# Part of the RWKV and sparse-attention preparation placed inside the even input projection

## What was changed

The order of the groups becomes index queries, misc, index weights, k, da (the first factors of decay and rate lora), r, v, q_b, gate; it was index queries, misc, index weights, r, k, v, q_b, da, gate. The jobs "norm" (sum of the squares of the scaled keys), "decay" and "rate" (second factors of the loras) and "expand" (the inverse norm spread over its heads) enter the projection's list, and the work on ScalarE, GpSimd and VectorE that belongs to them goes with them. The products of the rates and keys move from VectorE to GpSimd. The masks are made by GpSimd in the projection. The projection has two raw weight buffers where there were three; the scratch of the norm lies in the tile of W. The score jobs start with the group da, which is group 6 as k was; the 12 pairs then spread over da, r, v and three of four parts of q_b. The preparation keeps the key and value products, the gate's second factor (its weights are loaded in this stage), the bonus, the reciprocals and their products, and the zero rows. The warm-up matmuls at its start are gone.

```diff
-    w = SplitWeights(nc, c, ctx)
+    hT = SplitNorm(c, ctx, m.W)
+    w = SplitWeights(nc, c, ctx, raw=2)
...
-              + columns("r", A_WIDTH) + columns("k", A_WIDTH) + columns("v", A_WIDTH) + columns("qb", B_WIDTH)
-              + [("da", 0, GC, [P]), ("gate", 0, GC, [P])])
+              + columns("k", A_WIDTH) + [("da", 0, GC, [P])] + columns("r", A_WIDTH) + columns("v", A_WIDTH)
+              + columns("qb", B_WIDTH) + [("gate", 0, GC, [P])])
-    FIRST_R, FIRST_K = 4, 6
+    FIRST_K, DA, FIRST_R, FIRST_V = 4, 6, 7, 9
...
-            if g >= FIRST_K and pairs:
+            if g >= DA and pairs:
...
+        elif g == DA:
+            jobs += [("norm", 0, 0)]
+        elif g == FIRST_R:
+            jobs += [(kind, 0, f) for f in range(FT) for kind in ("decay", "rate")]
+        elif g == FIRST_R + 1:
+            jobs += [("expand", 0, f) for f in range(FT)]
...
+                elif kind == "norm":
+                    pe.wait_ge(sel_made, 1)
+                    for i in range(FT):
+                        pe.wait_ge(sq_done, i + 1)
+                        last = nc.tensor.matmul(out[0:A_HEADS, :], sel[:, i, :], temp[:, i, :],
+                                                start=i == 0, stop=i == FT - 1)
...
+                elif kind == "norm":
+                    act.wait_ge(late_in, 16 * 8)
+                    act.wait_ge(raw_read, FT)
+                    for i in range(FT):
+                        A_(temp[:, i, :], K[:, i, :], ACT.Square, scale=vec[:, 2, i:i + 1]).then_inc(sq_done, 1)
...
+                if (kind, g, f) == ("project", FIRST_R, 1):
+                    act.wait_ge(clamped, 1)
+                    A_(norm[:, :], norm[:, :], ACT.Sqrt).then_inc(root, 1)
+                elif (kind, g, f) == ("project", FIRST_R + 1, 0):
+                    A_(m.W[:, :, :], m.W[:, :, :], ACT.Exp, scale=-DECAY).then_inc(decays, 1)
+                elif (kind, g, f) == ("project", FIRST_V + 1, 0):
...
+                        A_(temp[:, i, :], m.rate[:, i, :], ACT.Identity, scale=vec[:, 3, i:i + 1],
+                           bias=less_ka[:, i:i + 1]).then_inc(factor_done, 1)
...
+            for f in range(FT):
+                pool.wait_ge(kk_done, f + 1)
+                G_.tensor_tensor(m.rate[:, f, :], m.rate[:, f, :], m.kk[:, f, :], ALU.mult).then_inc(rated, 1)
+                pool.wait_ge(factor_done, FT)
+            for f in range(FT):
+                G_.tensor_tensor(K[:, f, :], K[:, f, :], temp[:, f, :], ALU.mult).then_inc(km_done, 1)
...
+                    elif (g, f) == (FIRST_V, 0):
+                        dve.wait_ge(cleared, 1)
+                        dve.wait_ge(decays, 1)
...
+                        link(V_.tensor_tensor_scan(W, W, temp.rearrange("p f n -> p (f n)"), 0.0, ALU.mult, ALU.add))
+                        dve.sem_inc(W_done, 1)
...
 mixers_prepare, sync:
+            sp.dma_start(g2[:, :], prm["g2"]).then_inc(g2_in, 16)
             sp.wait_ge(zeroed, 1)
             sp.dma_start(c.xrows.rearrange("(e r) n -> r e n", r=CAP)[0:MB, :, :],
...
 mixers_prepare, gpsimd:
             G_.memset(zero[:, :], 0.0).then_inc(zeroed, 1)
-            pool.wait_ge(W_done, 1)
             for f in range(FT):
...
                 pool.wait_ge(inv_done, f + 1)
                 G_.tensor_tensor(m.kmod[:, f, :], m.kmod[:, f, :], inv[:, f, :], ALU.mult)
...
 rwkv_chunks, gpsimd:
-            for i, (cmp, sign, chan) in enumerate(((ALU.is_gt, -1.0, -1), (ALU.is_gt, -1.0, 1),
-                                                   (ALU.is_gt, 1.0, -1), (ALU.is_ge, 1.0, -1))):
-                link(G_.memset(wide[:, i, :], sign))
...
             link(G_.memset(S[:, :, :], 0.0))
```

More of the change, by code:

```diff
@@ L1016, in __init__ @@
         self.high, self.low = (c.sb(n, [P, KD, T + 1], F32R, ctx=ctx) for n in ("hT_high", "hT_low"))
-        self.full = [c.sb(f"hT_full{i}", [P, T], ctx=scratch) for i in range(2)]
-        self.cut = [c.sb(f"hT_cut{i}", [P, T], ctx=scratch) for i in range(2)]
+        self.full = [scratch[:, i, :] for i in range(2)]
+        self.cut = [scratch[:, 2 + i, :] for i in range(2)]
         self.evacuated, self.masked = c.sem("hT_evacuated"), c.sem("hT_masked")
@@ L1390, in even_project @@
     gki = c.sb("ki_gain", [P, 1], ctx=ctx)
-    raw = [xn[:, i, 0:T + 1] for i in range(2)]
+    flat = xn[:, 0:2, :].rearrange("p t n -> p (t n)")
+    raw = [flat[:, i * (T + 1):(i + 1) * (T + 1)] for i in range(2)]
+    selT = flat[0:A_HEADS, 2 * (T + 1):2 * (T + 1) + FT * P].rearrange("h (f n) -> h f n", f=FT)
+    temp = xn[:, 2:4, :].rearrange("p t (a n) -> p (t a) n", a=2)
+    norm = m.wiT
+    sel = c.sb("select", [P, FT, A_HEADS], ctx=ctx)
+    less_ka = c.sb("less_ka", [P, FT], ctx=ctx)
+    R, K, V = m.rkv
+    vec = m.vec
+    mask_wide, masks_made = rl[:, :, 0:P], c.sem("masks_made")
     own, prm_in, late_in, gains_in = c.sem("dve_own"), c.sem("prm_in"), c.sem("late_in"), c.sem("gains_in")
@@ L1513, in _ @@
                     last = nc.tensor.matmul(out[:, :], (c.headones, c.ones)[g][:, :], squares[:, g, :],
+                                            start=True, stop=True)
+                elif kind == "norm":
[4 more added lines that the diff above has]
+                                                start=i == 0, stop=i == FT - 1)
+                elif kind == "expand":
+                    if f == 0:
+                        pe.wait_ge(sel_made, 2)
+                        pe.wait_ge(inverted, 1)
+                    last = nc.tensor.matmul(out[:, :], selT[:, f, :], norm[:, :], start=True, stop=True)
+                elif kind in ("decay", "rate"):
+                    if f == 0:
+                        pe.wait_ge(lora_in, 1)
+                        pe.wait_ge(late_in, 16 * 8)
+                    p = slice(0, HD) if kind == "decay" else slice(HD, P)
+                    last = nc.tensor.matmul(out[:, :], m.w2a2[p, f * P:(f + 1) * P], m.lo_da[p, :],
                                             start=True, stop=True)
@@ L1574, in _ @@
                     w.split_high(act, g + 2, groups[g + 2][2])
+                if (kind, g, f) == ("project", FIRST_R, 1):
[4 more added lines that the diff above has]
+                elif (kind, g, f) == ("project", FIRST_V + 1, 0):
+                    act.wait_ge(W_done, 1)
+                    act.wait_ge(less_made, 1)
+                    for i in range(FT):
+                        A_(temp[:, i, :], m.rate[:, i, :], ACT.Identity, scale=vec[:, 3, i:i + 1],
+                           bias=less_ka[:, i:i + 1]).then_inc(factor_done, 1)
         @block.gpsimd
@@ L1579, in _ @@
             G_ = nc.gpsimd
+            for i, (cmp, sign, chan) in enumerate(((ALU.is_gt, -1.0, -1), (ALU.is_gt, -1.0, 1),
+                                                   (ALU.is_gt, 1.0, -1), (ALU.is_ge, 1.0, -1))):
+                link(G_.memset(mask_wide[:, i, :], sign))
+                link(G_.affine_select(out=mask_wide[:, i, :], in_=mask_wide[:, i, :], compare_op=cmp, fill=0.0, base=0,
+                                      pattern=[[-chan, P]], channel_multiplier=chan))
+            for s in range(2):
+                link(G_.tensor_copy(m.mask[slice(s * CH, (s + 1) * CH), :, :], mask_wide[slice(s * CH, (s + 1) * CH), :, slice(s * CH, (s + 1) * CH)]))
+                link(G_.tensor_copy(m.eye[slice(s * CH, (s + 1) * CH), 0, :], c.ident[slice(s * CH, (s + 1) * CH), slice(s * CH, (s + 1) * CH)]))
+            pool.sem_inc(masks_made, 1)
             link(G_.memset(m.bias[:, 0, :], 0.0))
@@ L1582, in _, with hide_future @@
                              pattern=[[-1, P]], channel_multiplier=1)
-            for i, t in enumerate(tiles):
+            link(G_.memset(sel[:, :, :], 0.0))
+            for half in range(2):
+                p = slice(half * HD, (half + 1) * HD)
+                link(G_.affine_select(out=sel[p, :, :], in_=sel[p, :, :], compare_op=ALU.not_equal, fill=1.0,
+                                      base=-half, pattern=[[-2, FT], [1, A_HEADS]], channel_multiplier=0))
+            pool.sem_inc(sel_made, 1)
+            pool.wait_ge(hT.edge, 2)
+            pool.wait_ge(hT.low_done, KD)
+            link(G_.memset(selT, 0.0))
+            heads = selT.rearrange("h f (a n) -> h (f a) n", a=2)
+            link(G_.affine_select(out=heads, in_=heads, compare_op=ALU.not_equal, fill=1.0, base=0,
+                                  pattern=[[-1, A_HEADS], [0, HD]], channel_multiplier=1))
+            pool.sem_inc(sel_made, 1)
+            def hide_future(i):
+                t = tiles[i]
                 pool.wait_ge(scored, i + 1)
@@ L1587, in _ @@
                                  pattern=[[-1, P]], channel_multiplier=1).then_inc(causal, 1)
+            pool.wait_ge(clamped, 1)
+            G_.memset(temp, 0.0).then_inc(cleared, 1)
+            hide_future(0)
+            hide_future(1)
+            for f in range(FT):
[4 more added lines that the diff above has]
```

(88 more changed lines are left out.)

136 lines of the change are left out of this document (37 added, 99 removed).

## The computation

```python
h = rmsnorm(x, ev_norm[e])
r, k, v, q_b, c_kv, q_idx, k_idx, w_idx = jnp.split(h @ ev_w_in[e], split_points, axis=-1)
...
rkv = rkv + (token_shift(rkv) - rkv) * mu_rkv
dh = token_shift(h) - h
xw = h + dh * mu_lora[0]
xa = h + dh * mu_lora[1]
xg = h + dh * mu_lora[2]
decay = jnp.exp(-math.exp(-0.5) * jax.nn.sigmoid((w0 + jnp.tanh(xw @ w1) @ w2).astype(f32)))
iclr = jax.nn.sigmoid((a0 + (xa @ a1) @ a2).astype(f32))
gate = jax.nn.sigmoid(xg @ g1) @ g2
...
kk = heads(k * k_k)
kk = kk * lax.rsqrt(jnp.maximum(jnp.sum(kk * kk, axis=-1, keepdims=True), 1e-12))
k_mod = k.astype(f32) * (1.0 + (iclr - 1.0) * k_a)
...
bonus = jnp.sum(r_h * k_h * r_k, axis=-1, keepdims=True) * v_h
...
kv = (rmsnorm(c_kv, kv_norm) @ w_kv_up).reshape(b, t, 2, B_HEADS, HEAD_DIM)
dots = jnp.einsum('bqhd,bsd->bqhs', qib, k_i).astype(jnp.float32) * IDX_DIM ** -0.5
score = jnp.einsum('bqhs,bqh->bqs', jax.nn.relu(dots), wib.astype(jnp.float32)) * IDX_HEADS ** -0.5
_, sel = lax.top_k(score, topk)
```

## The kernel as it stood

| what | value |
|---|---|
| time, median of 3 runs | 1989.09 us (1985.52 to 1990.56) |
| the profiled execution: its own time | 1996.99 us |
| the profiled execution: its span | 1995.2 us |
| TensorE busy over the span | 1629.8 us, 82% |
| VectorE busy over the span | 649.6 us, 33% |
| ScalarE busy over the span | 432.1 us, 22% |
| GpSimd busy over the span | 181.9 us, 9% |
| TensorE busy in 80 to 120 us, 120 to 160 us, 160 to 200 us (40 us each) | 39.40, 39.55, 33.27 us |
| VectorE busy in the same stretches | 30.57, 27.30, 31.82 us |
| first instruction of the preparation stage | 199.49 us |
| first instructions of the scan | 257.83 us |
| first weight load of the scan | 262.28 us |

### Its profile

The page is one execution under the profiler, slowest core; times in us unless marked ns, Lnnn a source line. Parts: engine busy times, 40 slices in busy tenths (PEclk is TensorE's granted clock), DMA queues, the critical chain, the costliest instruction groups (busy, mean ns, idle before and its releaser), DMA issues. The chain is left out here.

```text
span 1995.2 us, 25725 instructions
## 1 busy us (share of the span) xinstructions
PE 1629.8 (82%) x10484; PEld 880.5 (44%) x10613; DVE 649.6 (33%) x1122; ACT 432.1 (22%) x782; POOL 181.9 (9%) x227
## 2 busy tenths in 40 slices
PE   7998768978969888787885899789699888877783
PEld 5676257844533333232332679554433333332231
DVE  4567656664321111111112633682411111110113
ACT  5332523443211100000001422571201000000001
POOL 0000433411100000000001000450100000000001
PEclk9999889988979989898887799988799889888896
DMA  5230600023679999999995420207589999999994
GB/s 157 76 85 1 126 3 3 4 86 119 283 278 399 395 401 405 399 397 400 399 397 200 144 85 22 85 1 303 215 321 398 405 404 400 400 394 391 383 358 147
DMA packets 101158, 492.29 MB, mean 247 GB/s; under 512 B 30896, under 2 KB 55472, under 8 KB 75952
## 3 DMA queue, kind: packets, MB, share of 16 engines
q1 hardware_dynamic: 88240, 461.26, 60.8%
q0 software_dynamic: 4608, 16.78, 2.1%
q10 hardware_dynamic: 8192, 12.59, 1.9%
HBM read 461.24 MB, written 29.36 MB: 246 GB/s over the span
## 5 line engine op out<-in xcount | busy, mean ns | idle before, releaser
L671 PE MATMUL ps<-w_unit,xT 128*48 128x512 f32 x1024 | 518.4, 665 | 146.2 <-DMA w_unit<-in_moe_w 143.6
L672 PE MATMUL ps<-w_unit,xT 128*48 128x512 f32 x1024 | 519.3, 666 | 0.0
L671 PEld LDWEIGHTS ps<-w_unit,xT 128*48 128x48 f32 x1024 | 135.4, 137 | 500.6 <-issue 497.4
L710 DVE TENSOR_TENSOR xT<-ps,gain 128x384 f32<-128x384 f32 x64 | 35.7, 558 | 740.4 <-PE ps L661 740.4
L700 PE MATMUL ps<-w_unit,hidT 128*48 128x512 f32 x512 | 238.8, 610 | 4.1 <-ACT hidT L727 3.1
L701 PE MATMUL ps<-w_unit,hidT 128*48 128x512 f32 x512 | 238.8, 610 | 0.0
L727 ACT ACTIVATE hidT<-ps 128x192 f32<-128x192 f32 x64 | 21.2, 331 | 647.8 <-PE ps L692 645.4
L1126 PE MATMUL ps<-hT_high,w_high 128*128 128x512 f32 (+1 forms) x344 | 140.3, 408 | 5.5 <-PE ps L1128 3.9
L1128 PE MATMUL ps<-hT_high,w_low 128*128 128x512 f32 (+1 forms) x344 | 136.9, 398 | 0.0
L1127 PE MATMUL ps<-hT_low,w_high 128*128 128x512 f32 (+1 forms) x344 | 136.7, 397 | 0.0
L672 PEld LDWEIGHTS ps<-w_unit,xT 128*48 128x48 f32 x1024 | 135.3, 137 | 0.0
(11 more groups left out here) (359 smaller groups left out, 2107.2 us busy)
## 6 DMA issues: line engine op xcount, KB each, us to landing
w_unit<-in_moe_w SPq DMA_DIRECT2D x188, 2048.0 KB, 38.5
x_rows<-sorted_rows SPq DMA_DIRECT2D x64, 192.0 KB, 41.9
expert_rows<-y ACTq DMA_DIRECT2D x128, 96.0 KB, 7.8
w_raw<-in_od_w_qkv SPq DMA_DIRECT2D x12, 1024.0 KB, 5.1
w_raw<-in_ev_w_in SPq DMA_DIRECT2D x10, 1024.0 KB, 5.5
w_unit<-in_moe_w SPq DMA_DIRECT2D x8, 1024.0 KB, 36.8
sorted_rows<-zero_rows SPq DMA_DIRECT2D x1, 6144.0 KB, 41.8
w_unit<-in_ev_w_out SPq DMA_DIRECT2D x2, 2048.0 KB, 8.6
```

The source lines that it names most:

```text
L671: nc.tensor.matmul(ps_1[b][0:MB, :], xT[b][:, k, :], w1[:, k, :], start=k == 0, stop=k == KD - 1)
L672: last = nc.tensor.matmul(ps_3[b][UP:UP + MB, :], xT[b][:, k, :], w3[:, k, :], start=k == 0, stop=k == KD - 1)
```

## A guess before measuring

The prediction took the projection as bound by busy TensorE and VectorE's closing search, the preparation by the zero rows' landing. Growth 7.5 + 12 + 5 = 24.5 us less 17.7 gave +7 us: 1995.5 us, range 1984 to 2006.

## Measured

The kernel now needs 0.54% more time.

| what | before | after |
|---|---|---|
| time, median of 20 runs each | 1989.29 us | 2001.8 us |
| ratio, with its 95% interval | | 1.0054 (1.0031 to 1.0077) |
| the profiled execution: its own time | 1996.99 us | 2014.30 us |
| the profiled execution: its span | 1995.2 us | 2012.6 us |
| first instruction of the preparation | 199.5 us | 232.1 us |

The kernel is slower by 0.54%, 10.7 us of 1989.29 (interval 6 to 15). The ratio compares fast runs alone, without one slow execution of 2026.60 us, and is not the quotient of the two medians, which lie 12.5 us apart. In the two traces the scan's first weight load comes 14.5 us later: the projection grew by 32.6 us, the preparation fell from 58.3 to 44.3 us, and the start of the scan before its first load from 4.45 to 0.41 us. What follows that load took 1732.9 us before and 1735.8 after.

The account below looks back on a forecast made before the run.

Parts of the forecast that it names:

- The saving: Preparation and scan's start: 13.6 us saved down to the zero rows' landing, 4.1 us by the masks, 17.7 us in all.
- The price of the products: TensorE in the projection: 16 more products of 512 columns, about 0.46 us each at full clock, add 7.5 us.
- New waits: TensorE in the projection: about 4.5 us at the norm, 5.5 us after eight lora products; 12 us with GpSimd's delay.
- some delay by GpSimd: Projection: GpSimd's products delay the work somewhat; no size of its own, counted within the 12 us of waits.
- The late last score: Projection's end: 17.3 us of TensorE from the last score, was 23.4, so VectorE's search comes about 5 us later.
- The sum: Whole kernel: projection grows by 24.5 us, 17.7 us are removed, net +7 us, about 1996 us.
- Slower: Whole kernel: the outcome slower, given a chance of 0.49, beside 0.36 for within and 0.15 for faster by over 0.3%.
- The forecast's way to the other side: Projection: 12 us of waits shrink to nearly nothing and input gets more bandwidth; kernel near 1982 us; faster by over 0.3%: 0.15.
- Its other half: Kernel's start: two weight buffers leave the input more bandwidth; no size of its own, part of the way to 1982 us.

## Review

### Why the prediction was right, and where its terms were off

**The measured outcome and its main cause.** The kernel became 0.54% slower (2001.8 us against 1989.29) because the projection grew by 32.6 us, while the preparation, from which the work was taken, could give back only 14.0 us (58.3 to 44.3) and the scan's start 4.0: the preparation can't end before the 6 MB of zero rows have landed, 42.3 us after their issue, though its computation ended 25.8 us ahead of the scan. With that write moved into the projection and nothing else changed, the stage took 19.3 us and the changed kernel 1983.7 us, ratio to before 0.9949 (0.9911 to 0.9988): the same work in the projection then makes the kernel faster. So without the floor under the preparation there is no loss. That a cheaper projection alone would undo it is not shown: with both waits of TensorE removed the ratio was still 1.0035 (1.0004 to 1.0067).

**The saving was forecast at 17.7 us: 13.6 in the preparation, held by the zero rows, and 4.1 of masks.** It was 14.0 and 4.0, with the write landing 42.3 us after its issue, 25 us behind the last computation. This step was right.

**The price of the products was forecast at 7.5 us, 16 products of 512 columns at 0.46 us each at full clock. This step failed in its size.** A product of 512 fp32 columns takes about 0.9 us at full clock (four products of the norm in 3.60 us with the clock at 1.00), and is recorded as two instructions, so that 0.46 us is the time of one record or of one product in a pair. The kernel before had the row in its preparation, with x8 for the four products of its norm:

```profile
205.93 3.60 PE L1740 MATMUL ps<-squares,select 128*8 128x512 f32 x8
```

Of such products only two that read different halves of the partitions run together, 1.05 to 1.13 us for the pair. With the norm, decay and rate products spread instead of in blocks and such pairs side by side, no waits and the clock at 1.00, TensorE ended 10.7 us behind the kernel that has the new order of groups but none of the jobs; the rows of the 16 products add up to 11.8 us, and that trace was 0.6 us ahead before its first new product. So the term is 10.7 us, good to about 1 us. The Trainium skill, "TensorE: Matmul & The Clock Gate", section "Part 3: Packing small matmuls — row/col tiling", says that products which occupy different rows of the array run concurrently; the 1.88 us of two decay products and the 1.05 us of a decay and a rate product agree.

**New waits were forecast at 4.5 us for the norm, right behind the group da, and 5.5 us at the block of eight decay and rate products; with some delay by GpSimd 12 us in all. The waits came nearly where they were said and were 1.5 us shorter in sum, and the term was still too small, as it had nothing for the clock.** Measured were waits of 4.8 and 3.7 us, each for ScalarE. The second came before the last pair of the block and not behind it: TensorE waited for a relu that ScalarE did behind the split, one table load and the root, and not two table loads. But in each the granted clock fell to 0.50, and the products after it ran at 1.2 GHz for some us: the norm's four took 5.36 us instead of 3.60. The changed kernel's TensorE ended 23.6 us behind the kernel with the order alone (217.28 against 193.64), so waits and half clock together are 23.6 - 10.7 = 12.9 us, of which the waits are 8.5. GpSimd comes on top: its products slowed VectorE's instructions between 180 and 201 us (the cut of a weight group took 2.17 us, and 1.23 with the products elsewhere), and the search started 11.4 us ahead of TensorE's last product instead of 15.8. That is 4.4 us, so what was forecast at 12 measured 17.3. The Trainium skill, "SBUF — State Buffer", section "Who interferes with whom", describes one pair of SBUF ports that VectorE and GpSimd share, held for a whole instruction, the other one blocking. The slowed rows fit this; no run here separates the port from other causes of the slowing.

**The late last score was forecast at 5 us.** The search on VectorE can start only behind the last score, which now has less of TensorE's work behind it. With the order changed alone the projection grew by 4.5 us (199.5 to 204.0) while TensorE ended within 0.4 us of where it had. This step was right.

**The sum.** Forecast: 24.5 of growth less 17.7, +7 us. Traces: 10.7 + 12.9 + 4.4 + 4.5 = 32.5 of growth (32.6 measured) less 18.0, +14.5 us at the scan's first load. Timed: +12.5 us between the medians, 6 to 15 us by the interval. Direction and range held, since both stages and what ends each of them were named; but the two mis-sized terms leaned the same way, the growth was a third larger than forecast, and it took a range 22 us wide to hold the result. "Slower" had been given 0.49, about an even chance. The forecast's way to the other side, waits that shrink to nothing, was also tried in part: with the norm, decay and rate products spread over four places and the squares made earlier both waits are gone, and the kernel still took 1998.23 us, ratio 1.0035 (1.0004 to 1.0067), as the price of the products, the order, GpSimd and the floor under the preparation stay. Its other half, an earlier start by the two weight buffers, is not seen: ScalarE writes the first tile of the normed input at 18.62 us, and at 18.72 before.

### What to carry to other kernels

Before work is moved out of a stage, look for what else the stage waits for: a transfer that lands just inside the old length (here at 246.5 of 256.9 us) is the new length, and it has to be moved first. Work put into a stage where TensorE is 99% busy costs its full price there, and a job that TensorE must wait for costs the wait and then some us at half clock, so its inputs should be made while TensorE still has other work. Read the price of a product from a row of the same type, width and partitions with the clock beside it: two products on different halves of the partitions took 1.05 to 1.13 us together, one alone 0.9.

### What was not expected of the hardware

- The same program ran its projection with two stretches of half clock in one execution and three in another. The third, near 152 to 164 us, follows the four products that spread the inverse norm over its heads and read 8 partitions (3.69 to 5.16 us for the four). TensorE was busy throughout, so it is no wait: in the second execution the windows from 156 to 164 us show it busy for 8.00 of 8 us at a clock of 0.55 and 0.60. It cost 3.1 us; the preparation started at 238.2 instead of 232.1 us, but 2.0 of these 6.1 us were there before the first tile of the normed input was written. Of the four other kernels with these products three had such a stretch right behind them: the one with GpSimd's products put back into the preparation (0.61 from 152 to 160 us), the one with the zero rows written from the projection (0.58), and the one with the norm, decay and rate products spread (0.65 from 144 to 148 us). The one with decay and rate products side by side as well had none. What decides it was not shown.
- With the new order alone, an idle time of TensorE of 10.4 us instead of 6.3 came before the warm-up products; the clock was still at 0.50 twelve us later, and in that trace the preparation took 64.8 us instead of 58.3. The timed ratio of that kernel, 1.0008 (0.9981 to 1.0035), does not show these us, so they need not come in every execution.
